# Memory attention: the next head's key and value units are issued among the present head's scores and softmax

### Which function is being tuned?

```python
def memory_kv(mem, g_in, w_k, w_v, g_k):
    m = rms_norm(mem, g_in)
    k = rms_norm((m @ w_k).reshape(B, M, MEM_HEADS, MEM_HEAD_DIM), g_k)
    v = (m @ w_v).reshape(B, M, MEM_HEADS, MEM_HEAD_DIM)
    return k, v

def memory_attention(h, mem_k, mem_v, w_q, g_q, w_o):
    q = rms_norm((h @ w_q).reshape(B, L, MEM_HEADS, MEM_HEAD_DIM), g_q)
    s = jnp.einsum('blhd,bmhd->bhlm', q, mem_k).astype(jnp.float32) * (MEM_HEAD_DIM ** -0.5)
    p = jax.nn.softmax(s, axis=-1).astype(mem_v.dtype)
    o = jnp.einsum('bhlm,bmhd->blhd', p, mem_v).reshape(B, L, D_MODEL)
    return o @ w_o
...
        x = x + memory_attention(rms_norm(x, norm_mem[l]), mem_k, mem_v, w_mq[l], mq_head_norm[l], w_mo[l])
```

### What does the change do?

The key and value units write TP banks rather than ACC. Head 0's two units are issued ahead of the loop. For heads 0 to 2 the next head's key unit is issued between the query's token sums and the scores, and the next head's value unit between the scores and the transposes of the probabilities. Their results stay in the two TP banks until VectorE copies them to MF and MV at the beginning of the next head. The sample's transposed probabilities go to an ACC bank in place of the third TP bank. ScalarE and VectorE split the weight units at the places that follow from this. The last head of each layer has nothing issued among its scores and softmax. No matmul is added or removed.

```diff
--- before.py
+++ after.py
@@ -741,20 +741,25 @@
                                                      MEM[:, mt, (pair * 2 + c) * P:(pair * 2 + c + 1) * P], ident[:, :])
                     mm.then_inc(s["tp_ready"], 1)
                 pe.wait_ge(s["tp_free"], t.last("tp", 4))
+                def memory_unit():
+                    wh, wl = (unit3(w) for w in weights())
+                    bank = open_tp()
+                    for mt in range(2):
+                        cols = slice(mt * P, (mt + 1) * P)
+                        for c in range(C):
+                            mm = product(bank[:, mt * UW:(mt + 1) * UW], (MTH[:, c, cols], MTL[:, c, cols]),
+                                         (wh[:, c, :], wl[:, c, :]), c == 0, c == C - 1)
+                    mm.then_inc(s["tp_ready"], 1)
+
+                memory_unit()
+                memory_unit()
                 for i in t.loop(2, **PER["mem", "pe"]):
                     for head in range(2):
-                        for kv in range(2):
-                            wh, wl = (unit3(w) for w in weights())
-                            bank = open_acc()
-                            for mt in range(2):
-                                cols = slice(mt * P, (mt + 1) * P)
-                                for c in range(C):
-                                    mm = product(bank[:, mt, 0:UW], (MTH[:, c, cols], MTL[:, c, cols]),
-                                                 (wh[:, c, :], wl[:, c, :]), c == 0, c == C - 1)
-                            mm.then_inc(s["acc_ready"], 1)
+                        more = 2 * i + head + 1 < MEM_HEADS
                         features((XH, XL))
                         pe.wait_ge(s["mk"], t.next("mk").n)
                         pe.wait_ge(s["mc_in"], t.next("mc_in").at(0, 32))
+                        pe.wait_ge(s["tp_free"], t.last("tp", 4))
                         for src in (MF, MC[:, :, 0, :]):
                             bank = open_tp()
                             for dc in range(2):
@@ -770,6 +775,8 @@
                                 mm = nc.tensor.matmul(bank[0:rows(tt), tt:tt + 1], (SQ, SQT)[dc][:, tt * P:tt * P + rows(tt)],
                                                       ones[:, 0:1], start=dc == 0, stop=dc == 1)
                         mm.then_inc(s["tp_ready"], 1)
+                        if more:
+                            memory_unit()
                         pe.wait_ge(s["mq_lo"], t.next("mq_lo").n)
                         bank = open_acc()
                         for tt in range(4):
@@ -791,11 +800,12 @@
                                 mm = nc.tensor.transpose(bank[:, tt * P:(tt + 1) * P], PM[:, tt, mt * P:(mt + 1) * P], ident[:, :])
                             mm.then_inc(s["tp_ready"], 1)
                         pe.wait_ge(s["pms"], t.next("pms").n)
-                        bank = open_tp()
+                        bank = open_acc()
                         for mt, turn in enumerate((nc.tensor.matmul, nc.tensor.transpose)):
-                            mm = turn(bank[:, mt * NEW:(mt + 1) * NEW], SQT[0:NEW, mt * P:(mt + 1) * P], ident[0:NEW, 0:NEW])
-                        mm.then_inc(s["tp_ready"], 1)
-                        pe.wait_ge(s["tp_free"], t.last("tp", 4))
+                            mm = turn(bank[:, 0, mt * NEW:(mt + 1) * NEW], SQT[0:NEW, mt * P:(mt + 1) * P], ident[0:NEW, 0:NEW])
+                        mm.then_inc(s["acc_ready"], 1)
+                        pe.wait_ge(s["tp_free"], t.last("tp", 2 if more else 4))
+                        pe.wait_ge(s["acc_free"], t.last("acc", 2))
                         for dc in range(2):
                             bank = open_acc()
                             for which, (b, cols, n) in enumerate(((0, slice(0, SEQ), SEQ), (1, slice(SEQ, T), NEW))):
@@ -1228,19 +1238,19 @@
                 for p4 in range(4):
                     turned(lambda b: [(MTH[:, 2 * p4 + c, :], b[:, c * 2 * P:(c + 1) * 2 * P],
                                        PT[:, 2 * p4 + c, base + R_MEMIN:base + R_MEMIN + 1]) for c in range(2)])
+                split_high()
+                act.wait_ge(s["tp_ready"], t.next("tp").n)
+                split_high()
+                t.skip("tp", 1)
                 for i in t.loop(2, **PER["mem", "act"]):
                     for head in range(2):
+                        more = 2 * i + head + 1 < MEM_HEADS
+                        act.wait_ge(s["tp_ready"], t.last("tp"))
                         split_high()
-                        m = t.next("acc")
-                        act.wait_ge(s["acc_ready"], m.n)
-                        split_high()
-                        emptied(m)
+                        act.wait_ge(s["tp_free"], t.last("tp", 3))
                         for mt in range(2):
                             fn(QF[:, mt, 0:MEM_D], MF[:, mt, :], ACT.Square, accum_out=sm[:, mt:mt + 1]).then_inc(s["mk_sq"], 1)
-                        m = t.next("acc")
-                        act.wait_ge(s["acc_ready"], m.n)
-                        split_high()
-                        emptied(m)
+                        act.wait_ge(s["tp_free"], t.last("tp", 4))
                         fn(VMH[:, 0], MV[:], ACT.Copy).then_inc(s["vm_hi"], 1)
                         act.wait_ge(s["mc_in"], t.next("mc_in").at(0, 32))
                         fn(VMH[:, 1], MC[:, :, 1, :], ACT.Copy).then_inc(s["vm_hi"], 1)
@@ -1252,6 +1262,9 @@
                         for which in range(2):
                             turned(lambda b: [(KMH[:, which].rearrange("p a b -> p (a b)"), b)])
                         t.skip("tp", 1)
+                        if more:
+                            split_high()
+                            t.skip("tp", 2)
                         m = t.next("acc")
                         act.wait_ge(s["s_max"], t.next("s_max").n)
                         for tt in range(4):
@@ -1265,7 +1278,9 @@
                         act.wait_ge(s["mem_place"], t.next("mem_place").at(1))
                         for mt in range(2):
                             turned(lambda b: [(PMH[:, mt, 0:SEQ], b)])
-                        turned(lambda b: [(PMH[:, :, SEQ:T], b[:, 0:2 * NEW].rearrange("p (a b) -> p a b", a=2))])
+                        turned_acc(lambda b: [(PMH[:, :, SEQ:T], b[:, 0, 0:2 * NEW].rearrange("p (a b) -> p a b", a=2))])
+                        if more:
+                            split_high()
                         for dc in range(2):
                             row = bass.ds(i * 4 + (2 * head + dc), 1)
                             turned_acc(lambda b: [(YH[:, row, 0:SEQ], b[:, 0:1, :]), (YH[:, row, SEQ:T], b[:, 1:2, 0:NEW])])
@@ -1859,12 +1874,15 @@
                     turned(lambda b: [(MTL[:, 2 * p4 + c, :], b[:, c * 2 * P:(c + 1) * 2 * P], MTH[:, 2 * p4 + c, :],
                                        PT[:, 2 * p4 + c, base + R_MEMIN:base + R_MEMIN + 1]) for c in range(2)])
                 marker("mc_free").then_inc(s["mc_free"], 1)
+                split_low()
+                split_low()
+                keys, values = (take_tp()[0] for kv in range(2))
                 for i in t.loop(2, **PER["mem", "dve"]):
                     for head in range(2):
-                        split_low()
-                        bank, m = take_acc()
+                        more = 2 * i + head + 1 < MEM_HEADS
                         dve.wait_ge(s["mem_place"], t.next("mem_place").n)
-                        v.tensor_copy(MF[:], bank[:, :, 0:MEM_D]).then_inc(s["acc_free"], 1)
+                        v.tensor_copy(MF[:].rearrange("p a b -> p (a b)"), keys).then_inc(s["tp_free"], 1)
+                        v.tensor_copy(MV[:].rearrange("p a b -> p (a b)"), values).then_inc(s["tp_free"], 1)
                         split_low()
                         dve.wait_ge(s["mk_sq"], t.next("mk_sq").at(1))
                         t.skip("mk_sq", 1)
@@ -1874,9 +1892,6 @@
                             ins_ = v.scalar_tensor_tensor(out=MF[:, mt, :], in0=MF[:, mt, :], scalar=nwt[:, 2, mt:mt + 1], in1=GMK[:],
                                                           op0=ALU.mult, op1=ALU.mult)
                         ins_.then_inc(s["mk"], 1)
-                        bank, m = take_acc()
-                        v.tensor_copy(MV[:], bank[:, :, 0:MEM_D]).then_inc(s["acc_free"], 1)
-                        split_low()
                         dve.wait_ge(s["vm_hi"], t.next("vm_hi").at(1))
                         t.skip("vm_hi", 1)
                         v.tensor_tensor(VML[:, 0], MV[:], VMH[:, 0].bitcast(F32), ALU.subtract).then_inc(s["mv"], 1)
@@ -1894,6 +1909,9 @@
                         token_means(bank, m, MEM_D)
                         rsqrt(TT)
                         step(v.tensor_scalar(sm[:, 24:24 + TT], nwt[:, 2, 0:TT], MEM_D ** -0.5, None, ALU.mult))
+                        if more:
+                            split_low()
+                            keys, values = (TP[:, t.next("tp").slot(4)] for kv in range(2))
```

(4 more changed lines are left out.)

### Where does the old version spend its time?

The page is one execution under the profiler, slowest core; times in us unless marked ns, Lnnn a source line. Parts: engine busy times, 40 slices in busy tenths (PEclk is TensorE's granted clock), DMA queues, the critical chain, the costliest instruction groups (busy, mean ns, idle before and its releaser), DMA issues.

```text
span 3136.7 us, 43483 instructions
## 1 busy us (share of the span) xinstructions
PE 2792.0 (89%) x17912; PEld 2556.5 (82%) x17912; DVE 1973.3 (63%) x3318; ACT 1378.6 (44%) x1938; POOL 315.5 (10%) x457
## 2 busy tenths in 40 slices
PE   2999699988888999999899789999788889999996
PEld 1999677778878999999899777788688868888884
DVE  4667567765544443435676667765554579889987
ACT  1344256652332221213334246654333357777772
POOL 4000133310000000000000033330000100000001
PEclk9999899988978999999899889998798889999998
DMA  4422200002312222222222200002232389999995
GB/s 128 139 81 71 50 18 18 1 27 83 108 55 73 67 86 85 81 81 81 62 68 81 58 18 18 10 7 91 71 103 68 118 306 384 385 391 388 388 380 184
DMA packets 219142, 385.25 MB, mean 123 GB/s; under 512 B 34486, under 2 KB 156406, under 8 KB 218944
## 3 DMA queue, kind: packets, MB, share of 16 engines
q1 hardware_dynamic: 202640, 329.80, 30.0%
q0 software_dynamic: 16304, 52.66, 4.8%
HBM read 352.99 MB, written 29.44 MB: 122 GB/s over the span
## 4 chain that ended last, share of the span: by engine, by line
PE 70%; DVE 17%; ACT 8%; issue 2%; DMA 1%; POOL 1%; DVEq 0%; ACTq 0%; POOLq 0%
PE ACC L437 19%; PE ACC L439 19%; PE ACC L438 19%; PE TP L437 3%; PE TP L438 3%; PE TP L439 3%; ACT P L1156 2%; DVE XC L1558 1%; DVE WL L1380 1%; DVE PTL L1408 1%; ACT SQT L1156 1%; PE TP L921 1%; ACT PM L1258 1%; ACT WH L974 1%; PE TP L791 1%
## 5 line engine op out<-in xcount | busy, mean ns | idle before, releaser
L437 PE MATMUL ACC<-XH,WH 128*128 128x288 f32 x1984 | 589.0, 297 | 3.5 <-DVE WL L1380 3.5
L439 PE MATMUL ACC<-XH,WL 128*128 128x288 f32 x1984 | 591.7, 298 | 0.0
L438 PE MATMUL ACC<-XL,WH 128*128 128x288 f32 x1984 | 590.2, 297 | 0.0
L2074 DVE TENSOR_TENSOR WL<-MW,WH 128x2048 fp32r<-128x2048 f32 x192 | 436.9, 2289 | 75.7 <-ACT WH L1314 75.7
L974 ACT ACTIVATE WH<-RAW 128x2048 fp32r<-128x2048 f32 (+1 forms) x129 | 238.1, 1846 | 456.1 <-PE ACC L439 451.2
L1314 ACT ACTIVATE WH<-MW 128x2048 fp32r<-128x2048 f32 x192 | 367.9, 1917 | 144.6 <-PE ACC L439 93.1
L1380 DVE TENSOR_TENSOR WL<-RAW,WH 128x2048 fp32r<-128x2048 f32 (+1 forms) x129 | 284.0, 2202 | 152.7 <-ACT WH L974 152.5
L437 PEld LDWEIGHTS ACC<-XH,WH 128*128 128x128 f32 x1984 | 375.0, 189 | 5.7 <-DVE WL L1380 5.4
L438 PEld LDWEIGHTS ACC<-XL,WH 128*128 128x128 f32 x1984 | 375.2, 189 | 0.0
L439 PEld LDWEIGHTS ACC<-XH,WL 128*128 128x128 f32 x1984 | 373.9, 188 | 0.0
L437 PE MATMUL ACC<-YH,WH 128*128 128x288 f32 x864 | 257.9, 298 | 5.6 <-DVE YL L1408 3.9
(11 more groups left out here) (487 smaller groups left out, 6204.5 us busy)
## 6 DMA issues: line engine op xcount, KB each, us to landing
MW<-in_moe_w_dram SPq DMA_DIRECT2D x192, 1024.0 KB, 8.1
RAW<-in_w_in_dram SPq DMA_DIRECT2D x36, 1024.0 KB
RAW<-in_ffn_w_dram SPq DMA_DIRECT2D x30, 1024.0 KB
dispatched<-ZT POOLq DMA_DIRECT2D x4, 2048.0 KB, 17.8
RAW<-in_w_out_dram SPq DMA_DIRECT2D x8, 1024.0 KB
RAW<-in_w_mk_dram SPq DMA_DIRECT2D x8, 1024.0 KB
RAW<-in_w_mv_dram SPq DMA_DIRECT2D x8, 1024.0 KB
RAW<-in_w_mq_dram SPq DMA_DIRECT2D x8, 1024.0 KB
```

Of the source, the lines that this page charges most:

```text
L437: nc.tensor.matmul(out, a[0], b[0], start=first, stop=False)
L438: nc.tensor.matmul(out, a[0], b[1], start=False, stop=False)
L439: return nc.tensor.matmul(out, a[1], b[0], start=False, stop=last)
L2074: v.tensor_tensor(low, MW[raw_place(PLACE[key])][:].rearrange("p j n -> p (j n)"), high.bitcast(F32), ALU.subtract)\
```

### How long did it take before?

| | |
|---|---|
| median of 3 runs | 3135.9 us (3129.58 to 3138.05) |
| profiled execution, its own time | 3138.45 us |
| span of the profile | 3136.7 us |
| TensorE matmuls (PE) | 2792.0 us busy, 89% |
| weight loads (PEld) | 2556.5 us busy, 82% |
| VectorE (DVE) | 1973.3 us busy, 63% |
| ScalarE (ACT) | 1378.6 us busy, 44% |
| share of the chain that ended last | PE 70%, DVE 17%, ACT 8% |
| mean granted TensorE clock | 0.932 |

### Faster or slower?

Run time went down by 1.2%.

| | before | after |
|---|---|---|
| median | 3136.98 us (3129.58 to 3149.82, 4 runs) | 3101.11 us (3091.52 to 3104.87, 4 runs) |
| span of the profile | 3136.7 us | 3103.2 us |
| profiled execution, its own time | 3138.45 us | 3104.87 us |
| mean granted TensorE clock | 0.932 | 0.933 |

The ratio is 0.9877 with a 95% interval of 0.9836 to 0.9918: 36 us less by the medians, 33.5 us less between the two profiled spans.

The account below looks back on a forecast made before the run. The prediction took the kernel to be bound by TensorE's own order where the change acts. From 3136 us it took 31 us of waits and 16 us of clock, 3089 us, stated as 3090 us, between 3072 and 3110.

Parts of the forecast that it names:

- The waits: TensorE at six heads with a next head: 4.7 us softmax wait and 0.4 us ahead of the scores go, 31 us off.
- The clock: Around the softmax wait into the products with the values: some 2.7 us of lost clock back at six heads, 16 us.
- The length of a unit: Key or value unit on TensorE: 48 matmuls of about 0.283 us, about 13.6 us, longer than the 4.7 us softmax wait.
- The risk on the other side: Query unit's weights come late, TensorE waits some 6 us at six heads, clock falls there: 3142 us; slower given 0.02.

### Why was the prediction nearly right?

**The main cause of the 36 us is the softmax wait.** TensorE stood idle 4.7 us at each of eight heads until VectorE had divided the probabilities, 37.2 us in all. With the next head's value unit behind the scores, six of these waits are gone and 9.1 us are left, those of the last head of each layer: 28.1 us less. With both units ahead of the scores and all else as in the changed kernel, all eight waits were back and the kernel took 3145.5 us, 1.003 of before; with both units behind the scores it took 3101.6 us, the same as the change. Where the unit stands is what counts, not that the results are parked in other PSUM banks and not that ScalarE and VectorE split the weights at other places.

**The waits: right in mechanism and size, but for one that grew.** The forecast took 31 us off the path, 4.7 us for the softmax and 0.4 us ahead of the scores at six heads. The trace gives 28.1 and 2.2 us. It also said that the 1.0 us wait ahead of the products with the values, for the low parts of the probabilities, would stay. It grew to 1.5 us at the six filled heads, 3.6 us in all, since the transposes now take 1.04 us in place of 1.97 us while ScalarE and VectorE make their parts no faster. Net idle time: 26.9 us less.

**The clock: this step failed.** The forecast gave the clock 16 us, 2.7 us at each of six heads, and said that the token sums and the remaining short wait "may let the clock fall by themselves", without counting it. (Its rule was half of the mean of 3.4 and 8.3 us a head; worked out, that is 2.9 us and 17.6 us in all, so 16 us is also a slip in the sum.) The stages lost 45.5 us to the clock before and 41.1 us after: 4.4 us came back, a quarter of the term, and that is no more than the two layers of one execution differ by.

Taken fall by fall, as half of TensorE's busy time within each stretch at the lower clock, the falls around the softmax wait cost 24 us at the six filled heads before the change. They are gone, so more was removed than the forecast took. What it left out is what comes in their place. Behind the 1.5 us wait the clock now falls to 1.2 GHz at three of the six filled heads and costs 5.1 us each time, 15 us in all, and the last heads of the two layers, which are not filled, lose some 3 us more than before. The falls behind the token sums of the filled heads cost 8 us before and 8.5 us after. In all this count, which the windows of 2 us blur a little, gives 47 us before and 41 us after.

With the 1.5 us wait filled by scratch matmuls the falls behind it vanished at all six heads, and the stages lost 20.0 us in place of 41.1 and ran 18.5 us shorter. That these falls hang on this wait is shown. Why they come behind three of the six waits is not; the trace shows only that the other three heads had their fall earlier, behind the token sums. A softmax wait can give back clock of the forecast size: with scratch matmuls filling it in the kernel before, 19.5 us less were lost at eight heads, 2.4 us a head, and the stages ran 11.6 us shorter.

**The length of a unit: wrong, without harm.** The forecast multiplied 48 matmuls by their mean duration of 0.283 us and had 13.6 us. They start 0.12 us apart, so a unit takes 48 x 0.12 = 5.8 us. That still covers 4.7 us, but the margin is 1 us and not 9: that it sufficed was luck as far as the forecast goes. The Trainium skill (TensorE: Matmul & The Clock Gate, sections Single matmul latency and Back-to-back issue gap) keeps the two apart: by its formulas for bf16 operands, an estimate of 273 ns for the latency of one matmul with 256 columns at full clock and of 109 ns for the isolated gap. The trace, with other operands, is near both, with 0.28 and 0.12 us.

**The risk on the other side didn't come.** The forecast named, as the way to a slower kernel, that the query unit's weights would be split late and cost a wait of 6 us at each of six heads. The waits of the changed kernel have no row for them.

**Sum.** Forecast 3136 - 31 - 16 = 3089 us, stated as 3090 us; measured 3101.1 us, within 3072 to 3110. In the two memory stages 33.6 us came off in place of 47: the clock gave 11.6 us less than forecast and the idle time 4.1 us less, the longer short waits above all, and 2.3 us are in neither. The medians differ by 35.9 us, 2.3 us more than the stages of the two profiled executions, which makes the miss 11 us. With the clock term wrong by three quarters the time still lies in the range because the range was wide.

### What carries over to other kernels?

Work of the next iteration pays by the place that it takes: put it exactly behind the instruction after which the engine waits, and in the trace look up that wait and not the busy share. Size it by the distance between starts, not by the duration of one instruction. And look at the next short wait behind the one that is filled: it can grow when what stands ahead of it runs faster, and it can take over the falls of the clock. A second piece of work placed there (one unit behind the scores, one behind the transposes: 345.5 us in place of 364.0 us for the stages) recovers it there. The whole time, 3092.9 us against 3101.1 us, has overlapping intervals, so a gain over the change isn't shown.

### What did the runs show of the hardware?

A wait of TensorE of only 1.52 us, with some transposes ahead of it, can be followed by 10 us at a granted clock of 0.50 to 0.55. With just these 1.5 us filled by twelve scratch matmuls, it stayed at 1.00 there at all six heads. The Trainium skill (TensorE: Matmul & The Clock Gate, section A second HAM failure mode: psum-queue depth-cycling) tells of a kernel that cycles through PSUM banks, in which frequent short idle times between groups of matmuls make the clock go back and forth. The trace agrees that short idle times can do it, with the 1.52 us wait, which here is a wait for VectorE's result. It isn't regular: the same wait was followed by 1.00 at three of six heads, each of which had a fall behind the token sums (a 0.78 us wait and 20 matmuls of one column) before it.
